# Merge stage of a hybrid decoder layer: the residual and the first two w_out tiles moved into it, branch weights in a ring of two tiles

## The chip, the core and the metric

The kernel runs on one core of a Trainium2 chip. The metric is the device time of one execution in microseconds (us), the lower the better. A profile is one execution recorded by the hardware profiler; times in it are counted from the start of its span. TensorE (PE) does the matmuls and has a row of its own for weight loads (PEld); VectorE is DVE, ScalarE is ACT, GpSimd is POOL, SyncE is SP. SP and ACT each issue DMA transfers into a queue of their own (SPq, ACTq); the queues share 16 DMA engines.

## The reference, cut to what matters

One decoder layer over 1024 prompt tokens and 64 sample tokens, T = 1088 columns in the kernel, D = 1024 features.

```python
merged = (gates[:, :, 0] * (o_a @ w_branch_a)
          + gates[:, :, 1] * (o_b @ w_branch_b)
          + gates[:, :, 2] * (o_c @ w_branch_c))
x = x + merged @ w_out
u = rmsnorm(x, norm_ffn) @ w_up
# causal conv, SiLU gate, then x = x + (...) @ w_down, final RMSNorm
```

o_a has 384 columns, o_b 256 and o_c 128: 3, 2 and 1 tiles of 128 features.

## The kernel before, in words

Everything is held features first: a tensor of D features is KT = 8 tiles of 128 partitions by T columns. Each stage is one block in which every engine has its own instruction list; the order between engines is made by semaphores written out by hand, and a barrier of all engines stands between two stages. Buffers in SBUF are scoped: a stage's tiles are given back when it ends.

`stage_merge` (from L2310) computes `merged`, one output tile f after the other (8 tiles), and within a tile one unit for each branch, i = 0, 1, 2 (24 units, n = 3f + i).

- SP (L2333) loads the gate of each unit, 128 x 1088 floats or 0.557 MB, into a ring of four (`mg_gate`). From n = 4 on it first waits for the multiply of unit n - 4 (semaphore m).
- ACT first issues all loads of the branches' weights (L2361), three for each tile f (3, 2 and 1 blocks of 128 x 128, 0.393 MB together) into `wb`, which has room for all eight tiles. Each waits for the load of the same branch one tile earlier. Only then it goes through the tiles: wait for the tile's second add, cast `mg_acc` into `mh` (L2364).
- PE (L2350) waits, for each unit, for the multiply of unit n - 2 (PSUM has two sets of three banks) and for this branch's weights of this tile, then does three column chunks (384, 352, 352) for each of 3, 2 or 1 blocks. They are plain f32 matmuls, each of which the trace shows as two PE instructions: 36 for a tile.
- DVE multiplies the gate with PSUM in three chunks (L2377) into `mg_acc` (i = 0) or `mg_part`, and adds `mg_part` into `mg_acc` (L2381).
- POOL computes `ml = mg_acc - mh` (L129, helper `low`).

`stage_out_ffn` (from L2384) then runs a list of units: 8 of kind "out" (one tile of `merged @ w_out` each), then "up" and "down" units. The weights of every unit go the same way: SP loads them into the single tile `fu_wt` (0.524 MB, L2451) after the previous ones have been split; DVE casts them into `fu_wh` (helper `high`, L124); POOL makes `fu_wl = fu_wt - fu_wh` (helper `low`, L129); both have two slots. PE does three matmuls for each block and chunk (helper `product`, L135 to L137). For an out unit DVE adds PSUM onto the residual `x1` (L2686). `x1` (4.46 MB, from a DRAM copy `xt`) is loaded at the start of this stage by ACT (L2611) in three pieces: tile 0 after the first w_out load has landed, tiles 1 and 2 right behind it, tiles 3 to 7 after the second.

Of the kernel before, what the change touches and what calls it, by code (L numbers as in the profile page):

```python
# [22 lines left out]
P = 128  # L23
D = 1024
KT = D // P
SEQ, NB, NQ = 1024, 8, 8
TS = NB * NQ
T = SEQ + TS
# [98 lines left out]
def low(eng, dst, x, xh):  # L127

    return eng.tensor_tensor(dst.bitcast(F32R), x, xh, ALU.subtract)  # L129
# [14 lines left out]
@contextmanager  # L144
def semaphores(g):

    made = []

    def sem(name):
        made.append(g.nc.alloc_semaphore(name))  # L150
        return made[-1]
    g.sem = sem
    yield
    g.nc.clear_and_free_semaphores(made)
    g.nc.all_engine_barrier()


def build(nc, a, outs, scratch):

    with ExitStack() as ctx:  # L160
        g = Tensors()
        g.nc, g.a, g.o, g.dr = nc, a, outs, scratch
        sb = lambda name, shape, dt=F32: ctx.enter_context(nc.sbuf_tensor(name, shape, dt))
        g.ps = ctx.enter_context(nc.psum_tensor("ps", [P, 8, 512], F32))
        g.cf = sb("cf", [P, 2, P])
        g.ident, g.ones = g.cf[:, 0, :], g.cf[:, 1, :]
        g.par = sb("par", [P, NPROW])
        g.cw = sb("cw", [P, 3, UT])
        g.cst = sb("cst", [P, UT, 2 * NB])
        g.sbb = sb("sbb", [P, SBH])  # L170
        g.inv = sb("inv", [P, TP])
        c0 = PROWS["conv_b"][0]
        g.cb = g.par[:, c0:c0 + UT]
        g.col = lambda name, i: g.par[:, PROWS[name][0] + i:PROWS[name][0] + i + 1]
        tensor = lambda name, shape: nc.sbuf_tensor(name, shape, F32)
        g.pj = nc.dram_tensor("scr_pj", (IN_TILES - AT, P, T), F32, kind="Internal").ap()
        with tensor("o", [P, 6, T]) as g.branches:
            g.oa, g.ob, g.oc = g.branches[:, 0:3, :], g.branches[:, 3:5, :], g.branches[:, 5, :]
            with tensor("aux", [P, 3, P]) as g.aux:
                g.blk, g.tri, g.untri = (g.aux[:, i, :] for i in range(3))  # L180
                with tensor("pa", [P, AT, T]) as g.pa:
                    with semaphores(g), tensor("xl_a", [P, KT, TP]) as g.xl, tensor("xh_a", [P, KT, TP]) as g.xh:
                        g.s_xs = [g.sem(f"s_xs{i}") for i in range(5)]
                        g.s_ls = g.sem("s_ls")
                        stage_load(g)
                        a_project(g)
                    with semaphores(g):
                        stage_branch_a(g)
                with semaphores(g):
                    stage_branch_b(g)  # L190
                with semaphores(g):
                    stage_branch_c(g)
            with tensor("mh", [P, KT, T]) as mh, tensor("ml", [P, KT, T]) as ml:
                with semaphores(g):
                    stage_merge(g, mh, ml)
                with tensor("x1", [P, KT, T]) as x1:
                    with semaphores(g):
                        stage_out_ffn(g, mh, ml, x1)


def stage_load(g):
# [2105 lines left out]
CR = 2 + 2 * NB  # L2307


def stage_merge(g, mh, ml):  # L2310


    nc, a, V_ = g.nc, g.a, g.nc.vector
    wbr = [a[f"w_branch_{x}"][0].rearrange("(k p) (f n) -> p k f n", p=P, n=P) for x in "abc"]
    NG = 4
    with ExitStack() as ctx:
        sb = lambda name, shape, dt=F32: ctx.enter_context(nc.sbuf_tensor(name, shape, dt))
        wb = sb("wb", [P, 6, KT, P])
        gate = sb("mg_gate", [P, NG, T])
        acc = sb("mg_acc", [P, 2, T])  # L2320
        part = sb("mg_part", [P, T])
        s = {n: g.sem(f"mg_{n}") for n in ("b", "m", "add", "mh", "ml")}
        s_b = [g.sem(f"mg_b{i}") for i in range(3)]
        s_g = [g.sem(f"mg_g{i}") for i in range(NG)]
        first_tile = (0, 3, 5)
        units = [(f, i) for f in range(KT) for i in range(3)]
        with nc.Block() as block:
            @block.sync
            def _(eng):
                for n, (f, i) in enumerate(units):  # L2330
                    if n >= NG:
                        eng.wait_ge(s["m"], n - NG + 1)
                    eng.dma_start(gate[:, n % NG, :], g.pj[GATE_TILE - AT + KT * i + f]).then_inc(s_g[n % NG], 16)  # L2333

            @block.gpsimd
            def _(eng):
                for f in range(KT):
                    eng.wait_ge(s["mh"], f + 1)
                    low(eng, ml[:, f, :], acc[:, f % 2, :], mh[:, f, :]).then_inc(s["ml"], 1)

            @block.tensor
            def _(eng):
                for n, (f, i) in enumerate(units):
                    if n >= 2:
                        eng.wait_ge(s["m"], n - 1)
                    eng.wait_ge(s_b[i], 16 * f + 16)
                    for c, (c0, m) in enumerate(CH):
                        for k in range(3 - i):
                            o = first_tile[i] + k
                            mm = nc.tensor.matmul(g.ps[:, 3 * (n % 2) + c, 0:m], wb[:, o, f, :], g.branches[:, o, c0:c0 + m],  # L2350
                                                  start=(k == 0), stop=(k == 2 - i))
                    mm.then_inc(s["b"], 1)

            @block.scalar
            def _(eng):
                for f in range(KT):
                    for i in range(3):
                        at = slice(first_tile[i], first_tile[i] + 3 - i)
                        if f:
                            eng.wait_ge(s_b[i], 16 * f)  # L2360
                        eng.dma_start(wb[:, at, f, :], wbr[i][:, :, f, :]).then_inc(s_b[i], 16)  # L2361
                for f in range(KT):
                    eng.wait_ge(s["add"], 2 * f + 2)
                    nc.scalar.copy(mh[:, f, :].bitcast(F32R), acc[:, f % 2, :]).then_inc(s["mh"], 1)  # L2364

            @block.vector
            def _(eng):
                for n, (f, i) in enumerate(units):
# [10 lines left out]
                    if i:  # L2379
                        eng.wait_ge(s["m"], n + 1)  # L2380
                        V_.tensor_tensor(acc[:, f % 2, :], acc[:, f % 2, :], part[:, :], ALU.add).then_inc(s["add"], 1)  # L2381


def stage_out_ffn(g, mh, ml, x1):  # L2384
# [31 lines left out]
    with ExitStack() as ctx:  # L2416
        sb = lambda name, shape, dt=F32: ctx.enter_context(nc.sbuf_tensor(f"fu_{name}", shape, dt))
        ah, al = sb("ah", [P, PART, T]), sb("al", [P, PART, T])
        wt = sb("wt", [P, KT, P])
        wl, wh = sb("wl", [P, 2, KT, P]), sb("wh", [P, 2, KT, P])  # L2420
        crow = lambda f: rest[0:CR, f % 2 * 4 * P:(f % 2 + 1) * 4 * P]
        tok = rest[:, 8 * P:8 * P + NJ]

# [7 lines left out]
                 "st", "t0", "t1", "cv", "sg", "m", "act", "ah", "al", "co", "ct", "cc", "co2",  # L2431
                 "w", "gn", "tr", "te", "fq", "fa", "fs", "fm", "fr", "fi", "ya", "yv", "out")
        s = {n: g.sem(f"fu_{n}") for n in names}
        KEPT = ((0, 1), (1, 3), (3, KT))
        s_i = [g.sem(f"fu_i{i}") for i in range(len(KEPT))]
        s_c = [g.sem(f"fu_c{i}") for i in range(2)]
        source = {"out": lambda i, t, h: w_out[:, :, t * P:(t + 1) * P],
                  "up": lambda i, j, h: w_up[:, :, h * FF + j * P:h * FF + (j + 1) * P],
# [6 lines left out]
        with nc.Block() as block:  # L2445
            @block.sync
            def _(eng):
                for n, (kind, i, t, h) in enumerate(units):
                    if n:
                        eng.wait_ge(s["ws"], n)  # L2450
                    eng.dma_start(wt[:, 0:width(n)], source[kind](i, t, h)).then_inc(s["w"], 16)  # L2451
                for j in range(NJ):
                    eng.wait_ge(s["ya"] if j % 2 == 0 else s["yv"], j // 2 + 1)
# [7 lines left out]
            def _(eng):  # L2461
                def weights(n):
                    if n < NUM:
                        eng.wait_ge(s["wh"], n + 1)
                        low(eng, wl[:, n % 2, 0:width(n)], wt[:, 0:width(n)], wh[:, n % 2, 0:width(n)]).then_inc(s["ws"], 1)

                def add(t, sem, base):
# [6 lines left out]

                eng.memset(u[:, :, 0:2], 0.0).then_inc(s["z"], 1)
                eng.memset(tok[:, :], 1.0).then_inc(s["z"], 1)
                weights(0)
                weights(1)
                for n, (kind, i, t, h) in enumerate(units):
                    if kind == "out":  # L2480
                        weights(n + 2)
# [25 lines left out]
            def _(eng):  # L2507
# [4 lines left out]
                    return mm  # L2512

                def ready(n):
                    eng.wait_ge(s["ws"], n + 1)
                    if n >= 2:
                        eng.wait_ge(s["ev"], n - 1)

                def full(n):
# [85 lines left out]

            @block.scalar
            def _(eng):
                for i, (k0, k1) in enumerate(KEPT):
                    if i != 1:
                        eng.wait_ge(s["w"], 16 * (1 + i // 2))  # L2610
                    eng.dma_start(x1[:, k0:k1, :], g.dr["xt"][:, k0:k1, :]).then_inc(s_i[i], 16)  # L2611

                def square(t, n, sem, base):
                    eng.wait_ge(s["ev"], n + 1)
                    if t >= 2:
# [59 lines left out]
            def _(eng):  # L2675
                def weights(n):
                    if n < NUM:
                        eng.wait_ge(s["w"], 16 * (n + 1))
                        if n >= 2:
                            eng.wait_ge(s["mm"], n - 1)  # L2680
                        high(eng, wh[:, n % 2, 0:width(n)], wt[:, 0:width(n)]).then_inc(s["wh"], 1)

                def add(n, t):
# [62 lines left out]
                        eng.wait_ge(s["cv"], 2 * j + 2)  # L2746
                        V_.tensor_tensor(act[:, 0:E], cv[:, 0, 0:E], act[:, 0:E], ALU.mult).then_inc(s["act"], 1)

                weights(0)
                weights(1)  # L2750
                eng.wait_ge(s["z"], 2)
                for n, (kind, i, t, h) in enumerate(units):
                    if kind == "out":
                        eng.wait_ge(s_i[next(i for i, (k0, k1) in enumerate(KEPT) if k0 <= t < k1)], 16)
                        add(n, t)
                        weights(n + 2)
                        if t == KT - 1:
# [67 lines left out]
```

## Time and profile before

| what | value |
|---|---|
| median of 3 runs | 2615.77 us (2610.3 to 2619.48) |
| profiled execution, its own time | 2620.84 us |
| span of its profile | 2619.0 us |
| PE busy in the span | 2280.7 us (87%) |
| mean granted TensorE clock | 0.925 of full |
| merge stage, first gate issued to end of the last POOL subtraction | 1544.8 to 1646.5 us |
| out units, first matmul to last | 1654.6 to about 1752 us |

Rows of the timeline have: start us, length us, engine, line, operation, out<-in, shape, count, and in brackets how long the engine sat idle before and what ended that. An ACTq or SPq row is the issue of a transfer, not the transfer. When several like instructions are merged, the count says how many and the length runs from the first to the last. Rows of the windows view give, for a stretch, each engine's busy us with its count of instructions, the granted TensorE clock, the share of the DMA engines in use and GB/s. Rows of a DMA queue give packets, MB and the share of 16 engines; q1 is SP's queue and q10 ACT's.

### The profile page before, as it was taken

Reading aid. Unit: us, or ns where it says so; the run is one execution under the profiler, and the core shown is the slowest. Engines: PE = TensorE matmul, PEld = TensorE weight load, DVE = VectorE, ACT = ScalarE, POOL = GpSimd, SP = SyncE. Lnnn points to the kernel's source line nnn. Section 1 sums busy time; section 2 is a strip of 40 time slices with the busy share of each in tenths; the row PEclk is TensorE's granted clock in tenths of the full one; section 3 lists DMA queues with packets and bytes.
Section 4 is the critical chain, followed back from the end, with each engine's and each line's share of the span. In section 5 each row is a group of like instructions: output and inputs, shape, how many; then the busy total and the mean of one; then the engine's idle time right before and its main releaser. Section 6 shows DMA issues by size and latency. Waiting matters only on the chain. (4 is left out here: it accounts for less than half of the span.)

```text
span 2619.0 us, 45307 instructions
## 1 busy us (share of the span) xinstructions
PE 2280.7 (87%) x19175; PEld 2076.6 (79%) x19175; DVE 1175.9 (45%) x1702; ACT 426.3 (16%) x674; POOL 662.4 (25%) x607
## 2 busy tenths in 40 slices
PE   4999999999759986776777679799999999999985
PEld 3999999999548984434444556799999999999984
DVE  2341111111453323774764436138734743772752
ACT  4000001010411212661222401021000000100012
POOL 3212212121010000454440102333423422332331
PEclk6999999999779997897987789899999999999997
DMA  5112222222010001919996434311111111111112
GB/s 158 49 41 83 92 91 92 91 92 83 20 27 4 4 5 38 343 55 320 342 336 248 140 103 151 117 41 41 39 43 49 49 37 45 49 35 55 41 40 76
DMA packets 246309, 246.47 MB, mean 94 GB/s; under 512 B 23052, under 2 KB 225653, under 8 KB 244428
## 3 DMA queue, kind: packets, MB, share of 16 engines
q1 hardware_dynamic: 205248, 170.01, 20.9%
q10 hardware_dynamic: 32780, 51.50, 5.6%
q0 software_dynamic: 8080, 22.06, 2.5%
q8 instruction: 152, 2.49, 0.4%
q14 instruction: 49, 0.40, 0.0%
HBM read 206.89 MB, written 58.46 MB: 101 GB/s over the span
## 5 line engine op out<-in xcount | busy, mean ns | idle before, releaser
L135 PE MATMUL ps<-ml,fu_wh 128*128 128x352 f32 (+1 forms) x1248 | 409.8, 328 | 22.6 <-POOL fu_wl L129 17.5
L137 PE MATMUL ps<-mh,fu_wl 128*128 128x352 f32 (+1 forms) x1248 | 408.9, 328 | 0.0
L136 PE MATMUL ps<-mh,fu_wh 128*128 128x352 f32 (+1 forms) x1248 | 408.6, 327 | 0.0
L135 PE MATMUL ps<-xl_a,ap_wh 128*128 128x352 f32 (+2 forms) x1200 | 394.0, 328 | 8.8 <-POOL ap_wl L129 8.8
L136 PE MATMUL ps<-xh_a,ap_wh 128*128 128x352 f32 (+2 forms) x1200 | 394.8, 329 | 0.0
L137 PE MATMUL ps<-xh_a,ap_wl 128*128 128x352 f32 (+2 forms) x1200 | 393.9, 328 | 0.0
L489 DVE TENSOR_TENSOR ap_raw<-ps,inv 128x384 f32<-128x384 f32 x150 | 71.1, 530 | 463.9 <-PE ps L137 463.9
L135 PEld LDWEIGHTS ps<-ml,fu_wh 128*128 128x128 f32 x1248 | 235.7, 189 | 23.7 <-POOL fu_wl L129 23.7
L129 POOL TENSOR_TENSOR fu_wl<-fu_wt,fu_wh 128x1024 fp32r<-128x1024 f32 (+2 forms) x84 | 191.5, 2280 | 245.4 <-DVE fu_wh L124 245.4
L129 POOL TENSOR_TENSOR ap_wl<-ap_wt,ap_wh 128x1024 fp32r<-128x1024 f32 x50 | 120.2, 2404 | 478.4 <-DVE ap_wh L124 478.4
L136 PEld LDWEIGHTS ps<-mh,fu_wh 128*128 128x128 f32 x1248 | 236.4, 189 | 0.0
L137 PEld LDWEIGHTS ps<-mh,fu_wl 128*128 128x128 f32 x1248 | 235.3, 189 | 0.0
L135 PEld LDWEIGHTS ps<-xl_a,ap_wh 128*128 128x128 f32 x1200 | 226.0, 188 | 9.3 <-POOL ap_wl L129 9.3
L137 PEld LDWEIGHTS ps<-xh_a,ap_wl 128*128 128x128 f32 x1200 | 225.9, 188 | 0.0
L136 PEld LDWEIGHTS ps<-xh_a,ap_wh 128*128 128x128 f32 x1200 | 225.6, 188 | 0.0
L135 PE MATMUL ps<-fu_al,fu_wh 128*128 128x384 f32 x528 | 174.8, 331 | 10.8 <-POOL fu_wl L129 7.2
L137 PE MATMUL ps<-fu_ah,fu_wl 128*128 128x384 f32 x528 | 174.1, 330 | 0.0
L136 PE MATMUL ps<-fu_ah,fu_wh 128*128 128x384 f32 x528 | 173.3, 328 | 0.0
L2686 DVE TENSOR_TENSOR x<-x,ps 128x352 f32<-128x352 f32 (+1 forms) x120 | 56.6, 527 | 254.8 <-PE ps L137 254.8
L1608 PEld LDWEIGHTS ps<-cf,bs_pk 128*128 128x128 f32 x512 | 66.4, 161 | 74.3 <-DMA bs_pk<-in_cache_sb_k 56.0
L1608 PE MATMUL ps<-cf,bs_pk 128*128 128x128 f32 x512 | 82.0, 313 | 46.8 <-DMA bs_pk<-in_cache_sb_k 40.7
L2726 DVE TENSOR_TENSOR o<-ps,inv 128x384 f32<-128x384 f32 x132 | 59.5, 506 | 127.0 <-PE ps L137 127.0
(448 smaller groups left out, 3539.9 us busy)
## 6 DMA issues: line engine op xcount, KB each, us to landing
ap_wt<-in_w_in SPq DMA_DIRECT2D x50, 512.0 KB, 3.9
fu_wt<-in_w_up SPq DMA_DIRECT2D x44, 512.0 KB, 3.8
scr_pj<-ap_raw ACTq DMA_DIRECT2D x39, 544.0 KB, 2.7
out_win_sample<-in_cache_win SPq DMA_DIRECT2D x8, 2040.0 KB, 40.1
bs_pk<-in_cache_sb_k SPq DMA_DIRECT2D x112, 128.0 KB, 6.6
bs_pv<-in_cache_sb_v SPq DMA_DIRECT2D x112, 128.0 KB, 6.3
mg_gate<-scr_pj SPq DMA_DIRECT2D x24, 544.0 KB, 3.7
bs_pk<-in_cache_sb_k POOLq DMA_DIRECT2D x80, 128.0 KB, 5.7
```

Source lines behind the costliest of these rows:

```text
L129: return eng.tensor_tensor(dst.bitcast(F32R), x, xh, ALU.subtract)
L135: nc.tensor.matmul(out, wh, xl, start=start, stop=False)
L136: nc.tensor.matmul(out, wh, xh, start=False, stop=False)
L137: return nc.tensor.matmul(out, wl, xh, start=False, stop=stop)
L489: ins = nc.vector.tensor_tensor(raw[:, t % 2, 1 + c0:1 + c0 + n], g.ps[:, 3 * (t % 2) + c, 0:n], g.inv[:, c0:c0 + n], ALU.mult)
L1608: mm = nc.tensor.transpose(g.ps[:, 2 * (i % 2) + p, k * P:(k + 1) * P], pk[:, n % RK, i, k, p * P:(p + 1) * P], g.ident)
L2686: ins = V_.tensor_tensor(x1[:, t, c0:c0 + m], x1[:, t, c0:c0 + m], g.ps[:, 3 * (n % 2) + c, 0:m], ALU.add)
L2726: V_.tensor_tensor(u[:, h, 2 + c0:2 + c0 + m], g.ps[:, b0 + c, 0:m], inv[:, c0:c0 + m], ALU.mult)
```

## The change

In `build`, `x1` and the three weight buffers of the next stage (`fu_wt`, `fu_wh`, `fu_wl`) are now allocated around both stages. `stage_merge` loads x1 whole with one SP transfer behind gate 8, loads w_out's first two tiles on SP behind gates 5 and 11, and splits them on DVE and POOL. The branches' weights sit in a ring of two tiles: ACT issues those of tiles 0 and 1 at the start, and those of tile f + 2 after the cast of tile f; PE waits, at the first unit of a tile, for all three of its loads. `stage_out_ffn` counts these first two weight tiles as ready (`READY = 2`), starts its own loads with tile 2, and no longer loads x1. The three pieces of x1 (`KEPT`) are gone. DVE and POOL each lose `weights(0)` and `weights(1)` at the start of that stage, and DVE its waits for the pieces of x1.

```diff
-            with tensor("mh", [P, KT, T]) as mh, tensor("ml", [P, KT, T]) as ml:
+            with tensor("mh", [P, KT, T]) as mh, tensor("ml", [P, KT, T]) as ml, tensor("x1", [P, KT, T]) as x1, \
+                    tensor("fu_wt", [P, KT, P]) as g.wt, tensor("fu_wl", [P, 2, KT, P]) as g.wl, tensor("fu_wh", [P, 2, KT, P]) as g.wh:
...
-        wb = sb("wb", [P, 6, KT, P])
+        wb = sb("wb", [P, 2, 6, P])
-        s_b = [g.sem(f"mg_b{i}") for i in range(3)]
+        s_b = [g.sem(f"mg_b{i}") for i in range(2)]
@@ stage_merge, SP, in the loop over units n @@
+                    if n == 5:
+                        eng.dma_start(g.wt[:, :, :], w_out[:, :, 0:P]).then_inc(s["w"], 16)
+                    if n == 8:
+                        eng.dma_start(x1[:, :, :], g.dr["xt"]).then_inc(s["x1"], 16)
+                    if n == 11:
+                        eng.wait_ge(s["ws"], 1)
+                        eng.dma_start(g.wt[:, :, :], w_out[:, :, P:2 * P]).then_inc(s["w"], 16)
+                eng.wait_ge(s["x1"], 16)
@@ stage_merge, POOL, after the subtraction of tile f @@
+                    if f in (2, 4):
+                        eng.wait_ge(s["wh"], f // 2)
+                        low(eng, g.wl[:, f // 2 - 1], g.wt[:, :, :], g.wh[:, f // 2 - 1]).then_inc(s["ws"], 1)
@@ stage_merge, PE, for each unit @@
-                    eng.wait_ge(s_b[i], 16 * f + 16)
+                    if i == 0:
+                        eng.wait_ge(s_b[f % 2], 48 * (f // 2 + 1))
@@ stage_merge, ACT @@
-                for f in range(KT):
+                def weights(f):
+                    if f >= 2:
+                        eng.wait_ge(s["b"], 3 * (f - 1))
                     for i in range(3):
                         at = slice(first_tile[i], first_tile[i] + 3 - i)
-                        if f:
-                            eng.wait_ge(s_b[i], 16 * f)
-                        eng.dma_start(wb[:, at, f, :], wbr[i][:, :, f, :]).then_inc(s_b[i], 16)
+                        eng.dma_start(wb[:, f % 2, at, :], wbr[i][:, :, f, :]).then_inc(s_b[f % 2], 16)
+                weights(0)
+                weights(1)
                 for f in range(KT):
                     eng.wait_ge(s["add"], 2 * f + 2)
                     nc.scalar.copy(mh[:, f, :].bitcast(F32R), acc[:, f % 2, :]).then_inc(s["mh"], 1)
+                    if f + 2 < KT:
+                        weights(f + 2)
@@ stage_merge, DVE, after the add of unit n @@
+                    if i == 2 and f in (1, 3):
+                        eng.wait_ge(s["w"], 16 * (f // 2 + 1))
+                        high(eng, g.wh[:, f // 2], g.wt[:, :, :]).then_inc(s["wh"], 1)
@@ stage_out_ffn @@
+        wt, wl, wh, READY = g.wt, g.wl, g.wh, 2
@@ stage_out_ffn, SP, in the loop over units n @@
-                    if n:
-                        eng.wait_ge(s["ws"], n)
+                    if n < READY:
+                        continue
+                    if n > READY:
+                        eng.wait_ge(s["ws"], n - READY)
                     eng.dma_start(wt[:, 0:width(n)], source[kind](i, t, h)).then_inc(s["w"], 16)
@@ stage_out_ffn, PE @@
-                    eng.wait_ge(s["ws"], n + 1)
-                    if n >= 2:
+                    if n >= READY:
+                        eng.wait_ge(s["ws"], n - READY + 1)
                         eng.wait_ge(s["ev"], n - 1)
@@ stage_out_ffn, ACT @@
-                for i, (k0, k1) in enumerate(KEPT):
-                    if i != 1:
-                        eng.wait_ge(s["w"], 16 * (1 + i // 2))
-                    eng.dma_start(x1[:, k0:k1, :], g.dr["xt"][:, k0:k1, :]).then_inc(s_i[i], 16)
```

## Rows read from the trace of the kernel before

**Rows 1.** The page, its first part: busy us, share and instructions of each engine.

```profile
PE 2280.7 (87%) x19175; PEld 2076.6 (79%) x19175; DVE 1175.9 (45%) x1702; ACT 426.3 (16%) x674; POOL 662.4 (25%) x607
```

**Rows 2.** Timeline at the merge's start: ACT's issues, PE's first matmul.

```profile
1544.85 0.42 ACTq L2361 DMA_DIRECT2D wb<-in_w_branch_a  x1
...
1549.04 0.37 ACTq L2361 DMA_DIRECT2D wb<-in_w_branch_a  x1
...
1549.06 89.93 PE L2350 MATMUL ps<-o,wb 128*128 128x384 f32 x288 [5.76 <-DMA wb<-in_w_branch_a]
...
1553.21 0.37 ACTq L2361 DMA_DIRECT2D wb<-in_w_branch_b  x1
1555.23 0.35 ACTq L2361 DMA_DIRECT2D wb<-in_w_branch_c  x1
```

**Rows 3.** Windows of tiles 0 and 1 of the merge, weights' instructions alone.

```profile
1549.06:1561.89 12.83, 12.83 (x36) 7.70 (x37) 0.85 0.75 247
1561.89:1572.86 10.97, 10.97 (x38) 6.81 (x37) 1.00 0.86 258
```

**Rows 4.** Timeline of the merge's tiles 1 to 3, one row of each kind.

```profile
1571.39 1.42 DVE L2377 TENSOR_TENSOR mg_part<-mg_gate,ps 128x384 f32<-128x384 f32 x3 [2.24 <-PE ps L2350]
...
1577.04 1.10 ACT L2364 CAST mh<-mg_acc 128x1088 fp32r<-128x1088 f32 x1 [0.74 <-DVE mg_acc L2381]
...
1583.83 10.73 PEld L2350 LDWEIGHTS ps<-o,wb 128*128 128x128 f32 x36 [0.24 <-DVE mg_part L2377]
...
1589.18 2.49 POOL L129 TENSOR_TENSOR ml<-mg_acc,mh 128x1088 fp32r<-128x1088 f32 x1 [7.38 <-ACT mh L2364]
```

**Rows 5.** Timeline from the merge's end to the first out unit.

```profile
1644.03 2.48 POOL L129 TENSOR_TENSOR ml<-mg_acc,mh 128x1088 fp32r<-128x1088 f32 x1 [8.47 <-ACT mh L2364]
1647.28 7.66 SPq L2451 DMA_DIRECT2D fu_wt<-in_w_out  x2
...
1651.42 0.69 DVE L124 CAST fu_wh<-fu_wt 128x1024 fp32r<-128x1024 f32 x1 [8.59 <-DMA fu_wt<-in_w_out]
1652.19 2.34 POOL L129 TENSOR_TENSOR fu_wl<-fu_wt,fu_wh 128x1024 fp32r<-128x1024 f32 x1 [4.75 <-DVE fu_wh L124]
...
1654.59 0.69 PE L135 MATMUL ps<-ml,fu_wh 128*128 128x384 f32 x1 [15.59 <-POOL fu_wl L129]
```

**Rows 6.** Timeline of another stage's start (branch C, sample part).

```profile
1491.88 0.36 SPq L2170 DMA_DIRECT2D cs_hot<-c_cls  x1
...
1491.93 1.30 PE L2188 MATMUL ps<-cf,cs_win 128*128 128x128 f32 x5 [8.43 <-PEq L1899]
```

**Rows 7.** Windows, all engines: end of merge, first matmuls, the out units.

```profile
1638.90:1646.00 7.10, 0.10 (x1) 0.00 (x0) 3.76 (x5) 1.10 (x1) 1.97 (x1) 0.70 0.00 0
1646.00:1654.59 8.59, 0.01 (x1) 0.01 (x1) 0.69 (x1) 0.00 (x0) 2.99 (x4) 0.50 0.48 129
1654.59:1658.59 4.00, 4.00 (x12) 4.00 (x13) 0.00 (x0) 0.00 (x0) 0.00 (x0) 0.50 1.02 381
...
1655.00:1752.00 97.00, 96.63 (x576) 96.34 (x575) 15.18 (x30) 7.82 (x7) 33.91 (x15) 0.98 0.27 87
```

**Rows 8.** DMA queues at the merge's start, 1547 to 1553: gates on q1, weights on q10.

```profile
q1 hardware_dynamic: 491, 1.90, 79.3%
q10 hardware_dynamic: 808, 0.39, 22.5%
```

**Rows 9.** x1's last piece beside w_out's third tile: both issues, queues 1664-1667, then 1668-1670.

```profile
x<-scr_xt ACTq DMA_DIRECT2D x1, 2720.0 KB, 9.3
...
1662.86 0.37 SPq L2451 DMA_DIRECT2D fu_wt<-in_w_out  x1
...
q10 hardware_dynamic: 53, 1.15, 89.7%
q1 hardware_dynamic: 2, 0.00, 0.1%
...
q1 hardware_dynamic: 990, 0.50, 85.0%
```

More of the change, by code:

```diff
@@ L192, in build @@
                     stage_branch_c(g)
-            with tensor("mh", [P, KT, T]) as mh, tensor("ml", [P, KT, T]) as ml:
+            with tensor("mh", [P, KT, T]) as mh, tensor("ml", [P, KT, T]) as ml, tensor("x1", [P, KT, T]) as x1, \
+                    tensor("fu_wt", [P, KT, P]) as g.wt, tensor("fu_wl", [P, 2, KT, P]) as g.wl, tensor("fu_wh", [P, 2, KT, P]) as g.wh:
                 with semaphores(g):
[L195 to L198, printed above, removed]
+                    stage_merge(g, mh, ml, x1)
+                with semaphores(g):
+                    stage_out_ffn(g, mh, ml, x1)
 def stage_load(g):
@@ L2307, with stage_merge @@
 CR = 2 + 2 * NB
-def stage_merge(g, mh, ml):
+def stage_merge(g, mh, ml, x1):
     nc, a, V_ = g.nc, g.a, g.nc.vector
@@ L2321, in stage_merge @@
         part = sb("mg_part", [P, T])
-        s = {n: g.sem(f"mg_{n}") for n in ("b", "m", "add", "mh", "ml")}
-        s_b = [g.sem(f"mg_b{i}") for i in range(3)]
+        s = {n: g.sem(f"mg_{n}") for n in ("b", "m", "add", "mh", "ml", "x1", "w", "wh", "ws")}
+        s_b = [g.sem(f"mg_b{i}") for i in range(2)]
+        w_out = a["w_out"][0].rearrange("(k p) f -> p k f", p=P)
         s_g = [g.sem(f"mg_g{i}") for i in range(NG)]
@@ L2349, in _ @@
                             o = first_tile[i] + k
-                            mm = nc.tensor.matmul(g.ps[:, 3 * (n % 2) + c, 0:m], wb[:, o, f, :], g.branches[:, o, c0:c0 + m],
+                            mm = nc.tensor.matmul(g.ps[:, 3 * (n % 2) + c, 0:m], wb[:, f % 2, o, :], g.branches[:, o, c0:c0 + m],
                                                   start=(k == 0), stop=(k == 2 - i))
@@ L2418, in stage_out_ffn @@
         ah, al = sb("ah", [P, PART, T]), sb("al", [P, PART, T])
-        wt = sb("wt", [P, KT, P])
-        wl, wh = sb("wl", [P, 2, KT, P]), sb("wh", [P, 2, KT, P])
+        wt, wl, wh, READY = g.wt, g.wl, g.wh, 2
         crow = lambda f: rest[0:CR, f % 2 * 4 * P:(f % 2 + 1) * 4 * P]
@@ L2433, in stage_out_ffn @@
         s = {n: g.sem(f"fu_{n}") for n in names}
-        KEPT = ((0, 1), (1, 3), (3, KT))
-        s_i = [g.sem(f"fu_i{i}") for i in range(len(KEPT))]
         s_c = [g.sem(f"fu_c{i}") for i in range(2)]
@@ L2463, in weights @@
                     if n < NUM:
-                        eng.wait_ge(s["wh"], n + 1)
+                        eng.wait_ge(s["wh"], n - READY + 1)
                         low(eng, wl[:, n % 2, 0:width(n)], wt[:, 0:width(n)], wh[:, n % 2, 0:width(n)]).then_inc(s["ws"], 1)
@@ L2476, in _ @@
                 eng.memset(tok[:, :], 1.0).then_inc(s["z"], 1)
-                weights(0)
-                weights(1)
                 for n, (kind, i, t, h) in enumerate(units):
@@ L2677, in weights @@
                     if n < NUM:
-                        eng.wait_ge(s["w"], 16 * (n + 1))
-                        if n >= 2:
-                            eng.wait_ge(s["mm"], n - 1)
+                        eng.wait_ge(s["w"], 16 * (n - READY + 1))
+                        eng.wait_ge(s["mm"], n - 1)
                         high(eng, wh[:, n % 2, 0:width(n)], wt[:, 0:width(n)]).then_inc(s["wh"], 1)
@@ L2747, in up @@
                         V_.tensor_tensor(act[:, 0:E], cv[:, 0, 0:E], act[:, 0:E], ALU.mult).then_inc(s["act"], 1)
-                weights(0)
-                weights(1)
                 eng.wait_ge(s["z"], 2)
@@ L2753, in _ @@
                     if kind == "out":
-                        eng.wait_ge(s_i[next(i for i, (k0, k1) in enumerate(KEPT) if k0 <= t < k1)], 16)
                         add(n, t)
```

## The prediction, made before the changed kernel was run

> **What bounds the kernel now.** The page first: TensorE is busy for 2280.7 of 2619.0 us [rows 1], so time is won only where it idles and lost wherever its start is put off. The edit touches the merge and the change-over to the out units; I read these two in the timeline, then the windows for the clock, then the DMA queues. Four things are to be seen there.
>
> - The merge is bound by TensorE: a tile takes 10.97 us, and between tile starts it pauses only 0.24 us [rows 3, 4]. Whatever delays one tile's first matmul delays all that follows.
> - It begins as soon as the first load of branch a is there: ACT issues that at 1544.85, its next issue, which waits for that landing, is at 1549.04, and the first matmul starts at 1549.06. ACT's later issues give the landings of the other two loads of tile 0, since each waited for one: b at 1553.21, c at 1555.23 [rows 2]. They fall under matmuls on branch a.
> - After the merge TensorE waits in a chain: POOL's last subtraction ends at 1646.51, SP issues w_out at 1647.28, DVE casts at 1651.42, POOL splits from 1652.19, the first matmul is at 1654.59 [rows 5].
> - The out units then keep TensorE busy 96.63 of 97 us [rows 7]: they shift as one piece.
>
> **The change part by part.** Below, S is by how much the merge starts later; times after that are of the old trace plus S.
>
> *The chain at the change-over* goes away: both tiles of w_out are split already. What is left is the barrier. In a stage whose TensorE has nothing to wait for, its first matmul stands 0.05 us behind SP's first issue [rows 6]; so the first out matmul comes at 1647.33 in place of 1654.59: -7.3 us. Below, 0.3 us less; above, the clock: it had fallen to 0.50 (1.2 of 2.4 GHz) well before 1654.59, and stayed there for the first 4.00 us of matmuls [rows 7]. The idle that remains, from 1639.0 (0.10 us of matmul from 1638.90 on [rows 7]) to 1647.33, still reaches into the stretch where it was 0.50 throughout, so I take nothing for it; 1.9 us more, the loss worked out below, is the bound.
>
> *The new wait at the merge's start*: TensorE waits for all three loads of tile 0. By [rows 2] the last lands at 1555.23: S = 6.2 us, and TensorE starts at half clock in either case. Behind it nothing helps, since all gates needed are there. If c landed with b it would be 4.2; if the three loads of tile 1, now issued straight behind, mixed with those of tile 0, 0.393 MB more at 0.38 MB per us (2.29 MB in the 6 us of [rows 8]) add 1.0: 7.2. I take 6.2.
>
> *x1 in the merge.* One transfer of 4.46 MB on SP behind gate 8, which is issued when unit 4's multiply is done, 1571.39 + 1.42 = 1572.8 [rows 4]; x1 follows at 1573.2. With gate 8 that is 5.01 MB: 13.1 us at 0.383 MB per us. A transfer costs 2.7 us besides: w_out's 0.524 MB took 4.1 from issue to cast [rows 5], less 1.4 at that rate. So the data end near 1587.6.
>
> Meanwhile ACT issues tile 3's weights, after the cast of tile 1 (1577.04 + 1.10 [rows 4]): 1578.2. TensorE wants them at 1583.83 [rows 4], 5.7 us later. What do small packets get beside a large transfer? Two rows differ. Beside gates, at the merge's start, the weights' queue moved 0.39 MB in 6 us [rows 8]; and from the first issue to c's landing passed 10.4 us [rows 2], by which tile 3 would be complete at 1588.6, 4.8 late. Beside x1's last piece w_out's third tile, issued at 1662.86, moved 2 packets from 1664 to 1667, while x1 moved 1.15 MB, and 990 packets in the two microseconds from 1668 [rows 9]: it stood still until x1 was through. By that, tile 3's weights move only after 1587.6, and beside gates 9, 10 and 11, which SP has queued behind x1 by 1583.8 (multiplies of units 5, 6 and 7): together 0.39 + 1.67 MB, 5.4 us, and half of the 2.7 for landing: 1594.4, 10.5 late. First after x1, ahead of the gates, they would land at 1587.6 + 1.0 + 1.4 = 1590.0, 6.2 late. It is x1 in both cases, so I go by [rows 9], and take the middle of its two answers: 8.5 us, ends 4.8 and 10.5.
>
> The Trainium skill (DMA: Bandwidth & Descriptors, section Queues, rings and completion order) says that each DMA engine takes turns between queue rows and drains a whole packet, typically some 9 to 17 descriptors, before it switches. If x1, eight partition rows for each engine, is one packet, that agrees with [rows 9] and the sum stands; if it is several, tile 3's weights have their turns beside it, and the sum is that of the first rival.
>
> *The clock after this stall.* TensorE idles 8.5 us in mid-merge; in the 8.6 us ahead of the out units the clock was 0.50 [rows 7]. A start at half clock costs 12.83 - 10.97 = 1.9 us [rows 3]: +1.9.
>
> *Gates behind x1.* Gate 9 lands near 1587.6 + 1.5 + 1.4 = 1590.5; its multiply was due about 1589.7 (10.97 after the one of unit 6). That is 0.8 us, which PSUM's second set absorbs; under the stall it is nothing.
>
> *w_out's two tiles in the merge.* The first goes behind gate 5, far ahead of its cast. The second waits at n = 11 for POOL's split, which comes after the subtraction of tile 2: 1589.18 + 2.49 + 2.34 = 1594.0 [rows 4, 5]. Behind this wait on SP stands gate 12, due about 1600.6; 1.08 MB at 0.383 and 2.7 land it at 1599.6. In time by 1 us, by more under the stall; uncovered it costs what it is late. DVE's two casts of 0.69 us fit into its waits of 2.24 per unit, POOL's two splits of 2.34 into its waits of 8.47 per tile [rows 4, 5]. Nothing.
>
> *The ring.* From tile 4 on the weights are issued right after the cast two tiles earlier, 5.7 us ahead of need. A full 0.524 MB took 4.1 us [rows 5], and the last of three is issued about 1 us after the first: 0 to 1 us late for each tile, I take 0. *Removed*: x1's three pieces in the out stage; they delayed no matmul there, so 0. The third w_out tile is now issued at the stage's start, two tiles ahead: 0.
>
> Sum: 6.2 + 8.5 + 1.9 - 7.3 = +9.3 us. With all ends: 4.2 + 4.8 + 1.9 - 7.3 = +3.6, to 7.2 + 10.5 + 1.9 - 7.0 = +12.6. The profiled execution took 2620.84, 1.84 beyond its span; by its own measure it becomes 2630.1. It lies 5.1 above the median of the runs, and the sum is a difference, so I put it on the median: 2615.8 + 9.3 = 2625.1.
>
> **The rivals.**
>
> - *x1 doesn't hold up the weights* (not slower). ACT's small packets get their turn beside x1, and tile 3's loads land within 5.7 us; this decides it. For it: [rows 8], where two queues did move together. Against it: [rows 9]. Then S and the change-over are left: 6.2 - 7.3 = -1.1, with up to 0.8 for gate 9: 2614.7.
> - *ACT's queue is served first* once it has six loads waiting: tile 0's three land together, 0.2 MB or 0.5 us after a, and no stall: 0.5 - 7.3 = -6.8, 2609.0. Against it: b's and c's landings at 1553.21 and 1555.23, though both had been issued right behind a [rows 2].
> - *The ring is too short everywhere.* To the forecast, tiles 4 to 7 come 1 to 2 us late each because gates run beside their loads: 4 to 8 more, 2631. For it: the 1 to 1.5 us of slack; against it: between a tile's third multiply and the next tile's first no gate is issued, and the loads fall there.
>
> **How the numbers follow.** Forecast 0.6, first rival 0.2, second 0.08, third 0.12. What a measurement can tell from no change is about 0.3%, 7.8 us: the bounds are 2607.9 and 2623.6. Of the forecast's cases (+3.6 to +12.6, centre +9.3, runs scattering by some 4) about 0.65 lie above: 0.39; the third rival adds 0.11: slower 0.50. Faster: half of the second rival and a little of the first: 0.06. The rest, 0.44, is within. The range has to take in the first rival less scatter and the forecast's upper end plus scatter: 2611 to 2632. The forecast's own is 2619 to 2629.
>
> **What would show it.** In the timeline of the changed kernel: the merge's first matmul about 10.4 us after ACT's first issue, against 4.2; tile 3's first matmul 6 to 10 us after tile 2's last, ended by a branch weight's DMA, with a clock of 0.50 behind it; in the window of x1 nearly no packets on ACT's queue; first out matmul within 0.1 us of SP's first issue in that stage. The forecast is wrong if tile 3 starts on time (first rival), if the first matmul is still about 4 us after the issue (second), if later tiles wait for weights too (third), or if TensorE's start behind the barrier takes as long as before.

## The result, and the profile after

The changed kernel took 2621.18 us (median of 22 runs, 2617.64 to 2624.87) against 2614.43 us (22 runs, 2608.03 to 2628.32) for the kernel before: ratio 1.0024, 95% interval 1.0014 to 1.0034, or 3.7 to 8.9 us more, about 6.3. The forecast was 2625.1 us, in a range of 2611 to 2632. The profiled execution has a span of 2618.4 us. The page shows no difference of weight, as in [rows 1]:

```profile
PE 2275.9 (87%) x19175; PEld 2075.6 (79%) x19175; DVE 1176.2 (45%) x1702; ACT 425.8 (16%) x674; POOL 661.1 (25%) x607
```

The merge's start in the timeline, against [rows 2]: ACT's first and last issue for tiles 0 and 1, TensorE's first matmul.

```profile
1531.91 0.42 ACTq L2375 DMA_DIRECT2D wb<-in_w_branch_a  x1
...
1535.01 0.49 ACTq L2375 DMA_DIRECT2D wb<-in_w_branch_c  x1
1542.31 34.76 PE L2364 MATMUL ps<-o,wb 128*128 128x384 f32 x108 [11.96 <-DMA wb<-in_w_branch_c]
```

The first matmul comes 10.40 us after ACT's first issue, not 4.21, and what it waited for is now branch c. The 108 matmul instructions are tiles 0 to 2 in one piece; then TensorE stops. x1's issue, tile 3's first and last weight loads, and the matmul that ends the stop:

```profile
1566.12 0.43 SPq L2339 DMA_DIRECT2D x<-scr_xt  x1
...
1569.97 0.37 ACTq L2375 DMA_DIRECT2D wb<-in_w_branch_a  x1
...
1570.92 0.54 ACTq L2375 DMA_DIRECT2D wb<-in_w_branch_c  x1
...
1585.72 14.57 PE L2364 MATMUL ps<-o,wb 128*128 128x384 f32 x40 [8.65 <-DMA wb<-in_w_branch_c]
```

Tile 2 began at 1565.79, so tile 3 was due at 1576.76: it is 8.96 us late. The windows of tiles 0 and 1, of the stop, and of tile 3 in two parts, against [rows 3, 7]:

```profile
1542.31:1554.82 12.51, 12.51 (x36) 7.55 (x37) 2.86 (x7) 0.00 (x0) 0.00 (x0) 0.87 0.14 47
1554.82:1565.79 10.97, 10.97 (x38) 6.81 (x37) 6.83 (x12) 1.10 (x1) 2.49 (x1) 1.00 0.76 236
1577.00:1585.69 8.69, 0.08 (x1) 0.00 (x0) 3.74 (x5) 1.10 (x1) 3.58 (x2) 0.65 0.93 340
1585.69:1589.70 4.01, 3.98 (x7) 2.19 (x8) 0.00 (x0) 0.00 (x0) 1.20 (x1) 0.50 0.36 101
1589.70:1598.69 8.99, 8.99 (x31) 5.62 (x30) 2.86 (x7) 0.00 (x0) 0.00 (x0) 0.99 0.42 142
```

Within the stop the granted clock falls, tile 3 begins at 0.50 (1.2 GHz), and takes 13.00 us in place of 10.97. Meanwhile the DMA queues (q1 is SP's with x1 and the gates, q10 is ACT's with the weights), 1572 to 1578, 1579 to 1583 and 1584 to 1585:

```profile
q1 hardware_dynamic: 67, 2.33, 91.5%
q10 hardware_dynamic: 44, 0.02, 1.3%
...
q1 hardware_dynamic: 346, 1.30, 79.9%
q10 hardware_dynamic: 348, 0.17, 14.6%
...
q10 hardware_dynamic: 607, 0.29, 105.1%
q1 hardware_dynamic: 15, 0.02, 4.9%
```

In the first stretch x1 moves at 0.388 MB per us in packets of 34.8 KB (2.33 MB by 67), and 44 packets of weights get through of the 768 that tile 3 needs. They don't quite stand still. None starts before 1573, 3 us after the first issue; from 1575 to 1579, the last microseconds of x1, the two queues take turns, one packet for one:

```profile
q1 hardware_dynamic: 48, 1.67, 99.3%
q10 hardware_dynamic: 48, 0.02, 2.0%
```

From 1579 on the gates that SP had queued behind x1 move, and the counts are even again: 346 to 348. Only when SP's queue is nearly empty, from 1584 on, do the weights run, 607 packets in one microsecond.

At last the change-over, against [rows 5]: POOL's last subtraction, SP's first issue and the first out matmul.

```profile
1647.92 2.47 POOL L129 TENSOR_TENSOR ml<-mg_acc,mh 128x1088 fp32r<-128x1088 f32 x1 [8.48 <-ACT mh L2380]
1651.19 0.39 SPq L2472 DMA_DIRECT2D fu_wt<-in_w_out  x1
...
1651.24 0.66 PE L135 MATMUL ps<-ml,fu_wh 128*128 128x384 f32 x1 [8.36 <-PEq L155]
```

From the end of POOL's subtraction to the first out matmul it is 0.85 us, before 8.08.

### The profile page after: what moved, and what is told of

Its sections match the earlier page's. It is cut to its first block and busy times, and to the rows that moved or that the text cites. A ratio compares the mean times of both kernels' runs of the same rounds, so it can differ in the third digit from the quotient of the medians.

```text
span 2618.4 us, 45284 instructions
## 1 busy us (share of the span) xinstructions
PE 2275.9 (87%) x19175; PEld 2075.6 (79%) x19175; DVE 1176.2 (45%) x1702; ACT 425.8 (16%) x674; POOL 661.1 (25%) x607
## 5 line engine op out<-in xcount | busy, mean ns | idle before, releaser
L135 PEld LDWEIGHTS ps<-ml,fu_wh 128*128 128x128 f32 x1248 | 236.1, 189 | 16.7 <-issue 8.9
L135 PE MATMUL ps<-fu_al,fu_wh 128*128 128x384 f32 x528 | 175.5, 332 | 10.8 <-POOL fu_wl L129 7.2
```

The costliest lines, as they stand in the source:

```text
L135: nc.tensor.matmul(out, wh, xl, start=start, stop=False)
```

## The experiments

For each kernel I read three lengths from one profile (two for three of the kernels): the time ahead of the merge (to the first gate's issue), the **stretch** that the change touches (from there to the first out weights in TensorE), and the rest. The code differs in the stretch; behind it only the out units' loads do, and TensorE waits for none of these in either kernel. Ratios are to the kernel before, measured in the same series (its medians there are 2612.5 to 2614.4).

| kernel | ahead | stretch | rest | median, us | ratio, 95% interval |
|---|---|---|---|---|---|
| before | 1544.83 | 109.75 | 964.42 | 2614.43 | |
| before, second profile | 1530.13 | 110.60 | 968.97 | one run, 2611.61 | |
| changed | 1531.89 | 119.32 | 967.19 | 2621.18 | 1.0024 (1.0014 to 1.0034) |
| changed, second profile | 1537.19 | 119.00 | 964.31 | one run, 2622.37 | |
| tile 0's loads one by one | 1539.62 | 113.42 | 967.26 | 2619.22 | 1.0015 (0.9999 to 1.0032) |
| x1 behind the last gate | 1535.94 | 108.22 | 964.44 | 2610.34 | 0.9992 (0.9979 to 1.0004) |
| both | 1545.10 | 102.58 | 964.52 | 2609.65 | 0.9981 (0.9969 to 0.9992) |
| both, second profile | 1536.82 | 102.52 | 964.66 | 2606.02 | 0.9976 (0.9966 to 0.9986) |
| ring of three | 1535.88 | 108.50 | 968.92 | 2609.89 | 0.9984 (0.9973 to 0.9996) |
| x1 in eight pieces | 1539.07 | 117.50 | 968.83 | 2629.10 | 1.0061 (1.0040 to 1.0082) |
| w_out's tiles alone | 1544.00 | 103.43 | 969.07 | 2611.28 | 0.9995 (0.9984 to 1.0006) |
| half of x1 | 1534.93 | 108.33 | 964.44 | 2611.19 | 0.9993 (0.9980 to 1.0006) |

**The two suspected costs, each taken away.** First the wait for all three of tile 0's loads:

```diff
+        s_0 = [g.sem(f"mg_f{i}") for i in range(3)]
...
-                    if i == 0:
-                        eng.wait_ge(s_b[f % 2], 48 * (f // 2 + 1))
+                    if f == 0:
+                        eng.wait_ge(s_0[i], 16)
+                    elif i == 0:
+                        eng.wait_ge(s_b[f % 2], 48 * ((f + 1) // 2))
...
-                        eng.dma_start(wb[:, f % 2, at, :], wbr[i][:, :, f, :]).then_inc(s_b[f % 2], 16)
+                        eng.dma_start(wb[:, f % 2, at, :], wbr[i][:, :, f, :]).then_inc(s_b[f % 2] if f else s_0[i], 16)
```

> The changed kernel, except that TensorE waits for tile 0's three weight loads one by one, as the kernel before did. Theory (the wait for all three of tile 0's loads costs what lies between the landings of a and c): first matmul about 4.2 us after ACT's first issue instead of 10.4, 6.2 us less, about 2615. Tile 3 still starts about 9 us late. Rival (six loads issued at once delay a's own landing, as the loads share the queue): first matmul at 6 us or more, gain under 4 us, 2617 or more. Rival (an earlier start only meets x1 earlier and the stall of tile 3 grows by what was won): no change, 2621.

In its timeline TensorE has two waits in the merge, the first of them for branch a, ending 4.5 us after the first issue; the second, at tile 3, is still there:

```profile
1544.15 34.85 PE L2367 MATMUL ps<-o,wb 128*128 128x384 f32 x108 [6.06 <-DMA wb<-in_w_branch_a]
1587.35 12.88 PE L2367 MATMUL ps<-o,wb 128*128 128x384 f32 x34 [8.35 <-DMA wb<-in_w_branch_c]
```

The stretch is 5.90 us shorter than the changed kernel's first profile, 5.58 shorter than its second: close to the theory's 6.2, and both rivals fall there. Of the whole only 2 us show, in intervals of 3 and 4 us on either side; 2619 us by itself would fit the rivals.

Then x1:

```diff
-                    if n == 8:
+                    if n == 23:
                         eng.dma_start(x1[:, :, :], g.dr["xt"]).then_inc(s["x1"], 16)
```

> The changed kernel, except that x1's single transfer goes behind the last gate (unit 23) instead of behind gate 8, when all the branches' weights are issued. Theory (x1 holds up tile 3's weights): no stall at tile 3 and no half clock behind it, 9.0 + 2.0 = 11 us less, about 2610; x1 lands some 3 us ahead of the merge's end. Rival (the ring of two is what is late, and x1 only stood beside it): tile 3 or later tiles still wait several us, 2617 to 2621. Rival (x1 now ends last): the change-over waits for x1, gain under 6 us, 2615 or more.

Of TensorE's waits in the merge for a DMA only the one at its start is left in the view of the waits (us in all, times, longest):

```profile
PE ps L2364 <- DMA wb<-in_w_branch_c: 11.7, 1, 11.7
```

Tile 3 and all later ones start 0.24 us behind the end of the one before, the stretch is 11.1 us shorter, the whole 8 to 11 (by the ratios, by the medians). The ring of two is not late by itself, and x1 doesn't hold up the change-over: TensorE idles 8.4 us there, as in the changed kernel.

> Both edits together: tile 0's loads waited for one by one, x1 behind the last gate. Theory: the two costs are separate, 6.2 + 11 = 17 us less than the changed kernel, about 2604, which is 10 us under the kernel before (what is left is the shorter change-over, 7.2, and a clock that rises no later). Rival (the two overlap): 2608 to 2611.

The stretch is 16.7 us shorter than the changed kernel's. One by one the two edits gave 5.9 and 11.1, so the costs add up in it. It is 7.2 us shorter than that of the kernel before. The whole missed the forecast: 2609.65 lies in the rival's range, and by the ratios it is 11 us less than the changed kernel, not 17. It has the shortest stretch of all, so it ran again:

> The version with tile 0's loads waited for one by one and x1 behind the last gate once more, for a second profile and a second interval. From the first gate's issue to the first out matmul 102.6 us again; the whole 3 to 9 us less than the kernel before.

```profile
PE ps L135 <- PEq L155: 8.4, 1, 8.4
PE ps L2367 <- DMA wb<-in_w_branch_a: 5.8, 1, 5.8
```

These are all of TensorE's long waits in its stretch (the first is the barrier). The whole is 5.0 and 6.3 us less than before in the two series, and both intervals lie below 1, though either difference is under the 0.3% that the prediction took as its bound.

**Is it the weights, or the gates behind x1?** The ring gets a third tile; x1 stays where the change put it.

```diff
-        wb = sb("wb", [P, 2, 6, P])
+        wb = sb("wb", [P, 3, 6, P])
...
-                    if f >= 2:
-                        eng.wait_ge(s["b"], 3 * (f - 1))
+                    if f >= 3:
+                        eng.wait_ge(s["b"], 3 * (f - 2))
...
+                weights(2)
...
-                    if f + 2 < KT:
-                        weights(f + 2)
+                    if f + 3 < KT:
+                        weights(f + 3)
```

> The changed kernel with a ring of three tiles for the branches' weights, so that tile 3's loads are issued after the cast of tile 0, ahead of x1, and tile 4's beside x1 with 17 us to spare; x1 stays behind gate 8. Theory (what is issued while x1 moves stands still until x1 is through, and nothing else is slow): tile 3 starts on time and tile 4's loads, complete some 4 us after x1, are in time: 11 us less, about 2610. Rival (the gates queued behind x1 are what tile 3 waits for): TensorE stops in tile 3 for the multiply of unit 9 instead, 2617 or more.

```profile
PE ps L2364 <- DMA wb<-in_w_branch_c: 11.1, 1, 11.1
```

Again only the wait at the start is left in the merge. The stretch is 10.8 us shorter with x1's transfer untouched. No matmul waits because a gate behind x1 comes late. What made tile 3 late was that its loads were issued beside x1 with 6.8 us to go (1569.97 to 1576.76). Here tile 4's loads are issued beside x1, with 17.8 us to go, and they are in time.

**Is it x1's size, or the size of its packets?** Half of x1 behind gate 8, half behind gate 23:

```diff
-                    if n == 8:
-                        eng.dma_start(x1[:, :, :], g.dr["xt"]).then_inc(s["x1"], 16)
+                    if n in (8, 23):
+                        h = slice(0, 4) if n == 8 else slice(4, KT)
+                        eng.dma_start(x1[:, h, :], g.dr["xt"][:, h, :]).then_inc(s["x1"], 16)
...
-                eng.wait_ge(s["x1"], 16)
+                eng.wait_ge(s["x1"], 32)
```

> The changed kernel with half of x1 (four tiles, 2.23 MB, rows of 17.4 KB) behind gate 8 and the other half behind gate 23. Theory (tile 3's stall is the time that x1's transfer holds the DMA engines): the stall of 9.0 us shrinks by 2.23 MB at 0.383 MB per us, 5.8 us, to about 3; the clock may not fall then, up to 2 us more: 2613 to 2615. Rival (any transfer with large rows stalls the tile, whatever its size): still about 9 us, 2620.

```profile
PE ps L2365 <- DMA wb<-in_w_branch_c: 11.2, 2, 10.8
```

The second of the two waits is only 0.4 us: tile 3 starts 0.65 us late instead of 8.96. Halving the transfer took away 8.3 us of it, more than the 5.8 of its bytes; the rest is the gates, of which fewer are queued behind it when it is through. Its DMA queues from 1576 to 1578, and from 1578 to 1579:

```profile
q1 hardware_dynamic: 153, 0.56, 68.9%
q10 hardware_dynamic: 177, 0.09, 14.9%
...
q10 hardware_dynamic: 624, 0.30, 100.6%
q1 hardware_dynamic: 21, 0.06, 16.6%
```

One gate's bytes (0.56 MB) are left behind the half of x1, 2 us of turns, where the changed kernel had 5 us of them (1579 to 1584). The weights run free from 1578, 9.5 us after x1's issue at 1568.53; in the changed kernel it was from 1584, 17.9 us after. So some 5 of the 8.4 us are x1's bytes and some 3 the turns with gates. The stretch is 11.0 us shorter, 1.1 of them at the merge's start, where the wait for c is 9.3 to 10.4 us in these profiles. The rival falls. The theory had the wrong remainder, since it left out the gates.

Then the same bytes in eight transfers, one behind each of gates 8 to 15:

```diff
-                    if n == 8:
-                        eng.dma_start(x1[:, :, :], g.dr["xt"]).then_inc(s["x1"], 16)
+                    if 8 <= n < 8 + KT:
+                        eng.dma_start(x1[:, n - 8, :], g.dr["xt"][:, n - 8, :]).then_inc(s["x1"], 16)
...
-                eng.wait_ge(s["x1"], 16)
+                eng.wait_ge(s["x1"], 16 * KT)
```

> The changed kernel with x1 in eight transfers of one tile each (0.557 MB, like a gate), behind gates 8 to 15, instead of one of 4.46 MB behind gate 8. The same bytes go through the same queue while tiles 3 to 5 want their weights. Theory (the two queues take turns packet by packet, so weights stand still only beside x1's 34.8 KB rows): beside rows of 4.35 KB tile 3's 768 packets need at most some 9 us of turns, and the pairs of gate and piece leave the queue empty a fifth of the time: tile 3, 4 and 5 up to 3 us late each, 5 to 11 us less than the changed kernel, 2610 to 2616. Rival (the bytes ahead of them are what the weights wait for): as late as before, about 2621.

Theory and rival both missed. Tiles 3 and 4 start on time, but tile 5, due 10.97 us after tile 4's start at 1594.55, is 7.2 us late. SP waits at n = 11 for POOL's split until 1593.76, and then issues w_out, four gates and four pieces in one go, just ahead of tile 5's weights:

```profile
1593.76 0.38 SPq L2342 DMA_DIRECT2D fu_wt<-in_w_out  x1
...
1597.85 0.81 SPq L2339 DMA_DIRECT2D x<-scr_xt  x1
...
1598.73 0.37 ACTq L2375 DMA_DIRECT2D wb<-in_w_branch_a  x1
...
1612.80 35.44 PE L2364 MATMUL ps<-o,wb 128*128 128x384 f32 x108 [6.96 <-DMA wb<-in_w_branch_c]
```

Its DMA queues from 1604 to 1606, with all of SP's rows at 4.35 KB or less:

```profile
q1 hardware_dynamic: 187, 0.71, 88.2%
q10 hardware_dynamic: 188, 0.10, 16.1%
```

One packet of weights for one of SP's, as beside the gates above. At some 94 turns per microsecond, 768 of them take 8.2 us, longer than the 6.8 us that the loads have, if SP's queue is full for so long. So neither large packets nor bytes alone decide; what fits all these traces is the number of the other queue's packets that stand there, each at its own size. The stretch is 1.8 us shorter than the changed kernel's, but the whole was 8 us longer, in four runs. Its profile is 4.9 to 7.0 us longer than the two of the changed kernel, and all of that stands in code that is the same in both: 1.9 to 7.2 us more ahead of the merge, 1.6 to 4.5 more in the rest. Two profiles of one kernel differ there by as much (below). Why four runs lie so high is open.

**The part that pays, alone.** The kernel before with w_out's first two tiles loaded and split in the merge, and nothing else: `wb` with room for all eight tiles and one wait for each load, x1 in its three pieces in the out stage.

```diff
+                    if n == 5:
+                        eng.dma_start(g.wt[:, :, :], w_out[:, :, 0:P]).then_inc(s["w"], 16)
+                    if n == 11:
+                        eng.wait_ge(s["ws"], 1)
+                        eng.dma_start(g.wt[:, :, :], w_out[:, :, P:2 * P]).then_inc(s["w"], 16)
...
-                    if i != 1:
-                        eng.wait_ge(s["w"], 16 * (1 + i // 2))
+                    if i == 2:
+                        eng.wait_ge(s["w"], 16)
                     eng.dma_start(x1[:, k0:k1, :], g.dr["xt"][:, k0:k1, :]).then_inc(s_i[i], 16)
```

> The kernel before with one part of the change alone: w_out's first two tiles are loaded and split in the merge. The branches' weights keep room for all eight tiles and one wait for each load, x1 is loaded in the out stage in its three pieces as before. Theory (only the shorter change-over pays): 7.2 us less than the kernel before, about 2607, the merge itself as before. Rival (x1 in the out stage was hidden only behind the waits that are now gone): the first out tiles wait for x1, gain under 4 us, 2610 or more.

The stretch is 6.3 us shorter than before (7.2 by the second profile of before), close to that of the version with x1 in the merge (102.5). In the out units no tile waits for x1, TensorE is busy throughout:

```profile
1650.00:1745.00 95.00, 95.00 (x570) 94.77 (x568) 14.13 (x28) 7.82 (x7) 31.50 (x14) 0.98 0.25 88
```

So x1 in the merge brings at most 0.9 us of its own, as much as two profiles of the kernel before differ by. Of the whole only 1.3 us show, in an interval that takes in no change, and 2611.28 lies in the rival's range; it is the stretch that speaks for the theory. Its profile has a rest of 969.07, 4.6 above that of the first profile of before.

**What scatters.**

> The changed kernel once more, for a second profile. From the first gate's issue to the first out matmul 119.3 us again, within 1 us; what lies ahead of the merge, code that the change doesn't touch, differs by several us from one execution to the next.

> The kernel before once more, for a second profile. From the first gate's issue to the first out matmul 109.8 us again, within 1 us. If that holds, the difference of the two kernels in this stretch is 9.3 to 9.6 us, and a measured difference of the whole below it comes from stretches whose code is the same in both: the time ahead of the merge, or the clock's dips in the stages behind, differ between the two profiles of one kernel by as much.

The stretch holds within 0.9 us for both kernels. What lies ahead differs by 14.7 us between two profiles of the kernel before, and the rest by 4.6: in the same code, at the start of a later block of down units, the clock dips in one and not in the other. TensorE's longer waits from 1800 to 2600 are the same in both (three of 2.4 us for POOL's split and one of 3.6 among them), so it is the clock that differs. Windows of equal length there, the kernel before and its second profile (the granted clock is the third column from the end):

```profile
1918.00:1940.00 22.00, 19.62 (x119) 19.33 (x118) 5.65 (x12) 0.00 (x0) 6.25 (x5) 1.00 0.13 37
```

```profile
1904.00:1926.00 22.00, 19.61 (x111) 19.32 (x110) 5.66 (x12) 0.00 (x0) 6.06 (x5) 0.92 0.12 36
```

At two later places it is the same: 0.93 in the second profile against 1.00 (2340 to 2366, before 2354 to 2380), and 0.87 against 0.93 (2500 to 2526, before 2514 to 2540).

## Why the prediction was right, step by step

| term | forecast, us | first profiles, us | second profiles, us |
|---|---|---|---|
| change-over | -7.3 | -7.23 (8.08 to 0.85) | -6.96 (7.80 to 0.84) |
| wait for all of tile 0's loads | +6.2 | +6.19 (4.21 to 10.40) | +5.32 (4.51 to 9.83) |
| tile 3 late | +8.5 | +8.96 | +8.47 |
| half clock at tile 3 | +1.9 | +2.03 (10.97 to 13.00) | +2.42 (10.97 to 13.39) |
| tile 0, which starts at half clock | 0 | -0.32 (12.83 to 12.51) | -0.86 (13.68 to 12.82) |
| sum | +9.3 | +9.6 | +8.4 |

The stretch became 119.32 - 109.75 = 9.57 us longer, 8.4 by the two second profiles. So each step held in its place and within 0.9 us of its size. The whole became longer by 6.3 us, with 3.7 to 8.9 as interval, which takes in the second figure and just misses the first. The two to three microseconds between are not found in the stretch; the stretches with common code scatter by more than that in single profiles, and whether they differ on average is open. By the bound of 0.3% the measured 0.24% is no clear change, though the interval leaves out 1. So of the prediction's two large chances it is the 0.44, within, that came, not the 0.50 for slower.

- **The start.** Shown by the landing order in [rows 2] and by the experiment: with one wait for each load the 6 us come back. Issuing the six loads at once brought nothing: c is there 10.40 us after the first issue, against 10.38 in [rows 2], where each later load was issued only after a landing.
- **The stall.** Shown to come from x1 by two experiments that leave the ring or x1 alone: either the later x1 or the earlier loads take all of it away. What was off is the picture of it. The prediction had the weights stand still beside x1; in the trace they take turns with it, one packet of 512 B for one of 34.8 KB, and then one for one with the gates. That gives nearly the same lateness here. The weights came neither ahead of the three gates nor behind them but beside them, as in the later of the two answers from [rows 9], 10.5 us. It was 9.0, because x1 was through earlier than counted: 1587.6 + S is 1580.9 in the changed kernel's time, and from 1579 on gates move. That the middle of the two answers, 8.5, came so near is in part luck. One reading was off without harm: ACT issued tile 3's loads when its cast began (1569.97), not when it ended, so they had 6.8 us and not 5.7.
- **The rule of turns.** The Trainium skill (DMA: Bandwidth & Descriptors, section Queues, rings and completion order) lets an engine drain a whole packet, typically 9 to 17 descriptors, before it goes to the next queue row. The trace doesn't bear these figures out: its packets alternate one to one whatever their size (48 to 48 beside x1, 346 to 348, 187 to 188), so for sums of this kind the turn is one row of the transfer. The prediction's inference, that turns beside x1 would give the first rival's sum, was wrong: the weights had their turns, but with only 48 turns in 4 us tile 3 was late all the same.
- **The clock.** The idle ahead of the out units went from 15.6 to 8.4 us, and the first out matmuls still ran at half clock: nothing gained, as forecast. In mid-merge the clock fell to 0.50 during the 8.65 us stop, and that cost 2.0 us more.
- **The rivals.** x1 did hold up the weights; ACT's queue was not served first; and from tile 4 on each tile starts 0.24 us behind the end of the one before, so the ring is not too short elsewhere.
- **What cost nothing.** DVE's casts and POOL's splits of w_out in the merge, and SP's wait at n = 11, delayed no matmul, as forecast. The gates behind x1 came in time for their own multiplies, but they took turns with tile 3's weights. The eight pieces show that SP's wait does pile up its transfers; with gates and pieces behind it, tile 5 was 7.2 us late.

## What to carry to other kernels

A load moved into a busy stage is paid for by whatever else is loaded there with little time to spare: before moving it, list the small loads that are issued while it runs, count their packets and those of the other queue, and give one turn for one. The same transfer put behind the last of these loads, or these loads issued one tile sooner, cost no matmul a wait here (the stretch became 11 us shorter either way). And when several waits are folded into one to save semaphores, the first consumer starts with the last landing; where the loads land one after the other under its own work, that lag (6 us here) is the price.

## What was not expected of the hardware

- While both have transfers under way, the two DMA queues alternate evenly by packets whatever their sizes: 48 of 512 B against 48 of 34.8 KB in 4 us, 348 of 512 B against 346 of some 3.8 KB in another 4 us. A queue with small packets gets as many turns as the other, and so a fraction of the bytes: 0.17 against 1.30 MB.
- Short pauses of TensorE in the down units (2.4 us) are followed by a dip of the clock in some executions and not in others, in the same kernel and at the same place (0.92 against 1.00 in a window of 22 us). The time behind the stretch is 964.3 to 964.7 us in six of the twelve profiles and 967.2 to 969.1 in the other six.
